# Sums of squares of the layers' norms as token columns, spread back by products with the identity

## The edit

The sums of squares become columns: the squares of 128 tokens are the stationary operand and one column of ones the moving one, so that the sum of a token stands in its own partition, and 256 tokens make a 128x2 block. Root and reciprocal work on these two columns. `spread_pair` brings them back: the column, broadcast to 128x128, is stationary and the identity moving, which puts each token's value into all partitions of a bank, and ACT copies the bank to `rstd`. The exit's spreads stand in PE's queue a few products behind the sums, the entry's behind the fold. In the mixer the four products that turned `rstd` into columns go, since the columns are there. Some places in the queues move along: the exit's second inverse is one tile earlier on DVE, and the scale of each half waits for `rstd` to be set.

```diff
@@ -299,12 +299,21 @@
 
 
+def spread_pair(kit, pe, out, columns, half):
+
+    for c in range(2):
+        at = 2 * half + c
+        last = pe.matmul(out[:, c * P:(c + 1) * P], columns[:, at:at + 1].to_broadcast([P, P]), kit.square("ident"),
+                         start=True, stop=True)
+    return last
+
+
 class Entry:
 
 
-    SUM_BANK = (5, 2)
+    SUM_BANK, SPREAD_BANK = (5, 2), 5
     FIRST_BANKS = (0, 1, 7)
...
@@ -328,6 +338,8 @@
         def scale(n):
             half, t = divmod(n, KD)
+            if t == 0:
+                dve.wait_ge(*self.leave.rstd_set(half + 1))
             if n >= 4:
...
@@ -377,12 +389,23 @@
     def act_root(self, act, half):
         act.wait_ge(*self.folded(half + 1))
-        act.activation(self.kit.rstd[:, cols(half)], self.kit.banks[self.SUM_BANK[half]][:, HALF:], ACT.Sqrt,
+        act.activation(self.kit.in_cols[:, 2 * half:2 * half + 2], self.kit.banks[self.SUM_BANK[half]][:, HALF:HALF + 2], ACT.Sqrt,
                        scale=1.0 / (32 * D), bias=self.kit.eps[:, 0:1]).then_inc(self.rooted.sem, 1)
 
     def dve_rstd(self, dve, half):
+        columns = self.kit.in_cols[:, 2 * half:2 * half + 2]
         dve.wait_ge(*self.rooted(half + 1))
-        dve.reciprocal(self.kit.rstd[:, cols(half)], self.kit.rstd[:, cols(half)]).then_inc(self.rstd_ready.sem, 1)
+        dve.reciprocal(columns, columns).then_inc(self.in_inverted.sem, 1)
+
+    def pe_spread(self, pe):
+        pe.wait_ge(*self.in_inverted(2))
+        for half in range(2):
+            last = spread_pair(self.kit, pe, self.kit.banks[self.SPREAD_BANK][:, cols(half)], self.kit.in_cols, half)
+        last.then_inc(self.in_spread.sem, 1)
+
+    def act_rstd(self, act):
+        act.wait_ge(*self.in_spread(1))
+        act.activation(self.kit.rstd[:, :], self.kit.banks[self.SPREAD_BANK][:, :], ACT.Copy).then_inc(self.rstd_ready.sem, 1)
 
...
@@ -395,8 +418,11 @@
     def pe_fold(self, pe, half):
         pe.wait_ge(*self.part_copied(half + 1))
-        pe.matmul(self.kit.banks[self.SUM_BANK[half]][:, HALF:], self.kit.square("ones"), self.partial[:, cols(half)],
-                  start=True, stop=True).then_inc(self.folded.sem, 1)
+        for c in range(2):
+            last = pe.matmul(self.kit.banks[self.SUM_BANK[half]][:, HALF + c:HALF + c + 1],
+                             self.partial[:, half * HALF + c * P:half * HALF + (c + 1) * P], self.kit.square("ones")[:, 0:1],
+                             start=True, stop=True)
+        last.then_inc(self.folded.sem, 1)
 
...
@@ -420,6 +446,8 @@
             if self.leave and n == self.leave.LATE_SUM:
                 self.leave.pe_sum(pe, 1)
+            if self.leave and n == self.leave.LATE_SUM + 2:
+                self.leave.pe_spread(pe, 1)
             if n >= self.BEHIND:
...
@@ -451,6 +480,8 @@
                 if half == 0 and leave and t == leave.LATE_ROOT:
                     leave.act_root(act, 1)
+                if half == 0 and leave and t == leave.LATE_ROOT + 2:
+                    leave.act_rstd(act, 1)
                 if half == 0 and t == 4:
...
@@ -492,6 +523,11 @@
         self.out_summed, self.out_rooted, self.inverted = (kit.mark("out_summed", 2), kit.mark("out_rooted", 2),
                                                            kit.mark("inverted", 2))
+        self.out_spread, self.rstd_set = kit.mark("out_spread", 2), kit.mark("rstd_set", 2)
+
+    def sum_columns(self, half):
+        at = (1 - half) * HALF
+        return self.kit.banks[self.SUM_BANK][:, at:at + 2]
 
...
@@ -507,7 +543,7 @@
     def act_root(self, act, half):
         act.wait_ge(*self.out_summed(half + 1))
-        act.activation(self.kit.rstd[:, cols(half)], self.kit.banks[self.SUM_BANK][:, cols(half)], ACT.Sqrt,
+        act.activation(self.kit.out_cols[:, 2 * half:2 * half + 2], self.sum_columns(half), ACT.Sqrt,
                        scale=1.0 / (D * self.factor ** 2),
...
@@ -525,9 +561,19 @@
 
     def dve_inverse(self, dve, half):
+        columns = self.kit.out_cols[:, 2 * half:2 * half + 2]
         dve.wait_ge(*self.out_rooted(half + 1))
-        dve.reciprocal(self.kit.rstd[:, cols(half)], self.kit.rstd[:, cols(half)]).then_inc(self.inverted.sem, 1)
-        dve.wait_ge(*self.inverted(half + 1))
+        dve.reciprocal(columns, columns).then_inc(self.inverted.sem, 1)
+
+    def pe_spread(self, pe, half):
+        pe.wait_ge(*self.inverted(half + 1))
+        spread_pair(self.kit, pe, self.kit.banks[self.SUM_BANK][:, cols(half)], self.kit.out_cols, half).then_inc(
+            self.out_spread.sem, 1)
+
+    def act_rstd(self, act, half):
+        act.wait_ge(*self.out_spread(half + 1))
+        act.activation(self.kit.rstd[:, cols(half)], self.kit.banks[self.SUM_BANK][:, cols(half)],
+                       ACT.Copy).then_inc(self.rstd_set.sem, 1)
 
...
@@ -537,14 +583,16 @@
 
     def pe_sum(self, pe, half):
-        out, c = self.kit.banks[self.SUM_BANK][:, cols(half)], cols(half)
+        one, n = self.kit.square("ones")[:, 0:1], len(self.ends)
         pe.wait_ge(*self.out_added(self.full - 1))
         if half:
-            pe.wait_ge(*self.out_rooted(1))
-        pe.matmul(out, self.kit.square("ones"), self.total[:, c], start=True, stop=False)
-        for i, (t, _, _) in enumerate(self.ends):
-            pe.wait_ge(*self.out_squared(self.full + half * len(self.ends) + i + 1))
-            last = pe.matmul(out, self.kit.square("ones"), self.sq[:, t % 2, c], start=False, stop=(i == len(self.ends) - 1))
+            pe.wait_ge(*self.rstd_set(1))
+        for c in range(2):
+            out, tokens = self.sum_columns(half)[:, c:c + 1], slice(half * HALF + c * P, half * HALF + (c + 1) * P)
+            pe.matmul(out, self.total[:, tokens], one, start=True, stop=False)
+            for i, (t, _, _) in enumerate(self.ends):
+                pe.wait_ge(*self.out_squared(self.full + half * n + i + 1))
+                last = pe.matmul(out, self.sq[:, t % 2, tokens], one, start=False, stop=(i == n - 1))
         last.then_inc(self.out_summed.sem, 1)
...
@@ -593,7 +643,9 @@
                 dve.tensor_tensor(x[:, t, c], x[:, t, c], self.buf[:, t], ALU.add).then_inc(self.added.sem, 1)
 
-            self.leave.dve_inverse(dve, half)
+            if half == 0:
+                self.leave.dve_inverse(dve, 0)
+            dve.wait_ge(*self.leave.rstd_set(half + 1))
             for t in range(KD):
...
@@ -2310,6 +2364,8 @@
                     if f == 1 and k == 1:
                         self.entry.pe_fold(pe, 1)
+                    if f == 1 and k == 4:
+                        self.entry.pe_spread(pe)
                 last.then_inc(kit.w_used, 1)
...
@@ -2337,6 +2393,8 @@
                 if half == 1 and k == 4:
                     self.exit.pe_sum(pe, 0)
+                if half == 1 and k == 7:
+                    self.exit.pe_spread(pe, 0)
             if half == 0:
...
@@ -2355,6 +2413,7 @@
             if f == 0:
                 self.entry.act_root(act, 1)
+                self.entry.act_rstd(act)
             if f:
...
@@ -2390,7 +2449,7 @@
                 kit.w_make_lo(dve, g0 + 4)
                 self.entry.dve_rstd(dve, 1)
-                dve.wait_ge(*self.entry.rstd_ready(2))
+                dve.wait_ge(*self.entry.rstd_ready(1))
             if f >= 2:
...
@@ -2565,14 +2624,8 @@
             if t >= 5 and t != 7:
                 pe.wait_ge(*self.drained(max(i for i in range(t) if self.RING[i] == self.RING[t]) + 1))
-            if t == 4:
-                pe.wait_ge(*self.entry.rstd_ready(2))
-                for c in range(4):
-                    last = pe.matmul(kit.banks[4][:, c:c + 1], kit.rstd[:, c * P:(c + 1) * P], ident[:, 0:1], start=True,
-                                     stop=True)
-                last.then_inc(self.columns_turned.sem, 1)
             if t == 5:
-                pe.wait_ge(*self.columns_ready(1))
+                pe.wait_ge(*self.entry.rstd_ready(1))
                 pe.wait_ge(*self.lat_squared(3))
...
@@ -2585,6 +2638,8 @@
                 if t == 3 and k == 1:
                     self.entry.pe_fold(pe, 1)
+                if t == 3 and k == 4:
+                    self.entry.pe_spread(pe)
             last.then_inc(kit.w_used, 1)
...
@@ -3111,6 +3171,7 @@
         leave.act_root(act, 0)
         kit.w_make_hi(act, e0 + 1)
+        leave.act_rstd(act, 0)
         for t in range(3):
...
@@ -3120,6 +3181,8 @@
         for t in range(3, KD):
             drain(t - 3)
+            if t == KD - 2:
+                leave.act_rstd(act, 1)
             entry.act_round(act, 0, t)
...
@@ -3182,7 +3246,7 @@
         makes = {1: e0 + 1, 4: e0 + 2, KD: g0, KD + 1: g0 + 1, KD + 2: g0 + 2, KD + 7: g0 + 3}
         leave.dve_inverse(dve, 0)
-        entry.dve_tiles(dve, {s: lambda g=g: kit.w_make_lo(dve, g) for s, g in makes.items()}, KD - 1)
+        entry.dve_tiles(dve, {s: lambda g=g: kit.w_make_lo(dve, g) for s, g in makes.items()}, KD - 2)
 
```

(24 more changed lines are left out.)

## The computation

```python
def rmsnorm(x, g):
    xf = x.astype(jnp.float32)
    y = xf * lax.rsqrt(jnp.mean(xf * xf, axis=-1, keepdims=True) + EPS)
    return (y * g.astype(jnp.float32)).astype(x.dtype)

    for i in range(DEPTH_2):
        g = norm_gains[i]
        f = swiglu(rmsnorm(h, g[0]), ffn_gate[i, 0], ffn_up[i, 0], ffn_down[i, 0])
        h = h + MACARON * rmsnorm(f, g[1])
        mix = hybrid_mixer(rmsnorm(h, g[2]), cos_m, sin_m, cos_d, sin_d, w_in[i], q_norm[i],
                           w_q_up[i], kv_norm[i], w_kv_up[i], group_out_norm[i], w_out[i])
        h = h + rmsnorm(mix, g[3])
        f = swiglu(rmsnorm(h, g[4]), ffn_gate[i, 1], ffn_up[i, 1], ffn_down[i, 1])
        h = h + MACARON * rmsnorm(f, g[5])
        gate = jax.nn.sigmoid(rmsnorm(h, g[6]) @ w_ple_gate[i])
        h = h + rmsnorm((p[i].astype(h.dtype) @ w_ple[i]) * gate, g[7])
```

## Where the time went without the edit

| what | value |
|---|---|
| time, median of 3 runs | 2960.45 us (2960.32 to 2962.74) |
| span of the profiled execution | 2954.9 us (no time of its own is listed beside it) |
| PE busy | 2833.1 us, 96% |
| DVE busy | 1557.9 us, 53% |
| ACT busy | 1138.1 us, 39% |
| the chain that ended last | PE 66%, DVE 5%, ACT 1% |
| reciprocals of the exits in that chain (`DVE rstd_at`, L529) | 1% |

### Profiler output for the unedited kernel

One profiled execution on the slowest core, in us unless ns is written; L12 is line 12 of the kernel. 1 busy time (PEld: TensorE's weight loads), 2 busy tenths in 40 slices (PEclk: granted clock), 3 DMA queues, 4 the chain that ended last, 5 costly groups with the idle time before them and its releaser, 6 DMA issues.

```text
span 2954.9 us, 42766 instructions
## 1 busy us (share of the span) xinstructions
PE 2833.1 (96%) x17332; PEld 2348.9 (79%) x17332; DVE 1557.9 (53%) x2610; ACT 1138.1 (39%) x1885; POOL 243.4 (8%) x272
## 2 busy tenths in 40 slices
PE   6999989799999999999999999999999999999997
PEld 3865889778788888878888888788888788888886
DVE  5744466554454434856644435744436865544346
ACT  4333444242342223456422324522324564422234
POOL 0000064400000000200000000000000201000001
PEclk8999999999999999999999999999999999999998
DMA  6112000022232233311232332232333301323321
GB/s 241 65 64 79 1 9 4 15 79 95 91 100 94 99 104 110 105 40 44 86 100 94 99 107 81 84 100 93 100 107 105 97 30 51 100 93 100 100 93 58
DMA packets 69779, 244.93 MB, mean 83 GB/s; under 512 B 8464, under 2 KB 10640, under 8 KB 68944
## 3 DMA queue, kind: packets, MB, share of 16 engines
q1 hardware_dynamic: 69584, 242.21, 25.0%
HBM read 234.70 MB, written 3.15 MB: 80 GB/s over the span
## 4 chain that ended last, share of the span: by engine, by line
PE 66%; DVE 5%; ACT 1%; issue 1%; DVEq 0%; ACTq 0%
PE pair L247 20%; PE pair L249 20%; PE pair L248 20%; PE pair L2630 2%; PE pair L2659 2%; DVE work_at L333 1%; PE pair L2669 1%; DVE residual L339 1%; DVE h_lo_at L344 1%; DVE rstd_at L529 1%; DVE w_lo_at L190 1%; PE pair L392 0%; ACT w_hi_at L182 0%; PE pair L547 0%; PE pair L398 0%
## 5 line engine op out<-in xcount | busy, mean ns | idle before, releaser
L247 PE MATMUL pair<-h_hi_at,w_hi_at 128*128 128x512 f32 (+1 forms) x2112 | 782.1, 370 | 26.4 <-DVE h_lo_at L344 21.7
L248 PE MATMUL pair<-h_lo_at,w_hi_at 128*128 128x512 f32 (+1 forms) x2112 | 769.5, 364 | 0.0
L249 PE MATMUL pair<-h_hi_at,w_lo_at 128*128 128x512 f32 (+1 forms) x2112 | 769.4, 364 | 0.0
L182 ACT ACTIVATE w_hi_at<-w_raw 128x1024 fp32r<-128x1024 f32 x340 | 358.7, 1057 | 873.5 <-PE pair L249 862.2
L190 DVE TENSOR_TENSOR w_lo_at<-w_raw,w_hi_at 128x1024 fp32r<-128x1024 f32 x340 | 430.2, 1265 | 311.8 <-ACT w_hi_at L182 311.7
L247 PEld LDWEIGHTS pair<-h_hi_at,w_hi_at 128*128 128x128 f32 x2112 | 400.1, 189 | 108.0 <-DVE h_lo_at L344 30.5
L248 PEld LDWEIGHTS pair<-h_lo_at,w_hi_at 128*128 128x128 f32 x2112 | 400.7, 190 | 62.6 <-issue 0.5
L249 PEld LDWEIGHTS pair<-h_hi_at,w_lo_at 128*128 128x128 f32 x2112 | 400.4, 190 | 62.8
L2384 DVE TENSOR_TENSOR work_at<-pair,rstd_at 128x512 f32<-128x512 f32 x176 | 121.3, 691 | 350.5 <-PE pair L249 350.3
L247 PE MATMUL pair<-a_hi_at,w_hi_at 128*128 128x512 f32 (+1 forms) x792 | 290.1, 366 | 0.0
L248 PE MATMUL pair<-a_lo_at,w_hi_at 128*128 128x512 f32 (+1 forms) x792 | 289.4, 365 | 0.0
(11 more groups left out here) (428 smaller groups left out, 3880.2 us busy)
## 6 DMA issues: line engine op xcount, KB each, us to landing
w_raw<-in_weights SPq DMA_DIRECT2D x431, 512.0 KB, 3.4
residual<-in_x SPq DMA_DIRECT2D x1, 2048.0 KB, 10.6
cos_sin_at<-rope_table SPq DMA_DIRECT2D x2, 1024.0 KB, 4.8
by_sin_at<-delta_at SPq DMA_DIRECT2D x32, 64.0 KB, 2.0
by_sin_at<-kd_at SPq DMA_DIRECT2D x32, 64.0 KB, 2.0
out<-residual SPq DMA_DIRECT2D x16, 128.0 KB, 1.7
q_wide<-in_ctx SPq DMA_DIRECT2D x1, 1024.0 KB, 12.9
rope_table<-zb SPq DMA_DIRECT2D x1, 1024.0 KB, 4.2
```

The costliest lines, as they stand in the source:

```text
L182: eng.activation(self.w_hi[:, g % self.split].rearrange("p k n -> p (k n)"), self.w_raw[:, slot], ACT.Copy).then_inc(self.w_hi_ready, 1)
L247: pe.matmul(out, sh, mh, start=start, stop=False)
L248: pe.matmul(out, sh, ml, start=False, stop=False)
L249: return pe.matmul(out, sl, mh, start=False, stop=stop)
```

## A guess before measuring

PE was taken as never free in the GEMMs, its slack capping the gain at boundaries from a shorter DVE chain. Boundaries -9.7 us plus entries +4.8 us gave -4.9 us: 2955.5 us, range 2947 to 2964.

## Timing with the edit

The edit hardly moved the run time (+0.21%).

| | before | after |
|---|---|---|
| time, median | 2959.14 us (2956.33 to 2962.74, 12 runs) | 2965.18 us (2962.30 to 2968.50, 12 runs) |
| ratio after to before | | 1.0021, 95% interval 1.0013 to 1.0029 |
| span of the profiled execution | 2954.9 us | 2962.3 us (its own time 2964.08 us) |
| PE busy | 2833.1 us | 2848.0 us |
| DVE busy | 1557.9 us | 1507.3 us |

A forecast was written before the change was run, and what follows sets the result against it.

The forecast's parts named there:

- The entries' +4.8 us: Entry spreads in full GEMMs: 8 x 0.8 = +6.4 us, less 2 x 0.79 us of turned columns that go.
- The boundaries' -9.7 us: Sublayer boundaries: -1.3 us at four mixer boundaries, -0.5 at two PLE entries, -2.0 out of PLE, -1.5 at the end.
- its slack of 2.6 us out of the mixer: Mixer boundaries: PE's slack 2.6 us, less 0.5 left over, less 0.8 added, gives -1.3 us at each of four.
- Out of PLE and at the end the forecasts: Out of PLE -2.0 us, with its clock; at the end -1.5 us, both inverses being in the chain there.
- Into PLE 0.5 us was forecast: At each of two entries to PLE, -0.5 us, -1.0 us together; PE's slack there was 1.9 us of 29.
- the second half's reciprocal goes almost whole from DVE's chain: Each sublayer's exit: the second 128x256 reciprocal of 1.75 us goes almost whole, 1.6 us off DVE's chain.
- exchanging the first half's root and reciprocal for root, reciprocal, spread and copy: Each exit: 0.47 + 1.75 us exchanged for two small operations, a spread and a copy, estimated 1.2 us; 1.0 us gained.
- The count of the new products: On PE: eight passes (0.8 us) per exit spread and per entry spread; sums and folds cost about the same as columns.
- The 0.79 us: Time of four one-column fp32 products, eight passes, on PE, from which a pass was taken as 0.1 us.
- The way to a slower kernel that was named: PE waits some 0.5 us at 24 spreads for late root and reciprocal: 12 us, 2967 us; slower by over 0.2%: 0.15.

## Review

### Why the prediction was wrong

The prediction was 5 us faster, by a sum of 9.7 us that the boundaries between sublayers give and 4.8 us that the entries' spreads cost; the kernel became 6 us slower (2965.18 against 2959.14 us, ratio 1.0021, 1.0013 to 1.0029). The main cause is that the exits' values came back to DVE too late to gain anything (0.0 us), so that the entries' cost of 5 us was left. The two terms were measured apart:

1. The entries' +4.8 us came out. With the entries alone changed the kernel took 2963.73 us, 5.2 us over the kernel before (3 to 9 us by the 95% interval). They had nothing to gain: among PE's waits in the kernel before there is none for their reciprocals, and each entry now has a spread that holds PE for 1.01 us in the middle of a full GEMM. With these spreads made twice (1.91 us each) another 7.1 us came on top (2 to 12 us by the intervals), for 7.2 us of added PE time.
2. The boundaries' -9.7 us is the term that failed: it was 0.0. With the exits alone changed the kernel took 2958.58 against 2958.51 us (ratio 1.0001, 0.9992 to 1.0010). What was missing is that the values came back late to DVE. With the same exits, ACT's copies put ahead of the rounding of weights, and in PLE the spread ahead of a batch of sums, the kernel took 2952.16 us against 2958.43 (ratio 0.9979, 0.9970 to 0.9987): the order in the queues alone was worth some 6 us. The same moves in the whole change took it to 2958.67 us, level with the kernel before.

Point by point:

- That PE is nearly full at the boundaries, and that its slack of 2.6 us out of the mixer leaves a gain of some 1.3 us there, was right once the values came early. With the exits alone and early, that stretch became 1.5 us shorter, though it held 1.2 us of new products (two spreads of 0.45 us, two sums 0.15 us longer), and PE's idle time in it fell from 2.6 to 0.7 us. Into the mixer it was 1.9 us. Out of PLE and at the end the forecasts were too large even so: 2.0 and 1.5 us were forecast, 0.3 and 0.6 came. Into PLE 0.5 us was forecast and 0.9 came, but there the granted clock fell to 0.50 for a while before and not in this trace. (All this is from one trace, that of the fastest run, 2948.70 us.)
- That the second half's reciprocal goes almost whole from DVE's chain held at the boundaries before and after the mixer: the value was there as DVE came to it at three of these four, and 0.7 us late at one. Into PLE and out of it, it didn't hold. Into PLE, PE came to the spread 3.6 us after the reciprocal was done, behind products and a batch of sums, and DVE waited 2.68 us; out of PLE DVE waited 3.38 us in the first layer. Both are more than the reciprocal of 1.75 us that it was spared.
- That exchanging the first half's root and reciprocal for root, reciprocal, spread and copy gains 1.0 us was the step that failed first. It was priced as a sum of durations, 1.2 us; but it is a way of five handovers, from PE's sums to ACT, DVE, PE, ACT and DVE, and each step stands in its engine's queue behind other work. Out of the mixer, root start to first scale took 2.30 us before, 3.76 us after, and 2.40 us with the copy moved ahead of the weights; into the mixer and PLE 2.30 us before, 2.60 to 2.88 us after and 2.04 us with the copy moved; only out of PLE and at the end was it 1.68 us, a gain of 0.6 us. A root of 262 ns and a reciprocal of 165 ns were as small as was thought, and root, reciprocal, spread and copy together are 1.25 us (0.26, 0.17, 0.45 and 0.37); what was left out is, out of the mixer, 0.75 us until PE's queue came to the spread, and 1.4 us in which ACT, in its order, stood at and worked on a rounding of weights before the copy.
- The count of the new products was too low: 0.8 us for an entry's spread, and nothing for sums and folds. Counted from the first weight load to the next product's: entry spreads 8 x 1.01 us, folds 16 x 0.12 us more, sums of the exits 16 x 0.15 us more, exit spreads 16 x 0.45 us, less 2 x 1.00 us of turned columns; 17.6 us in all, where the prediction had 11.2 (6.4 for the entries, 6.4 for the exits inside the boundaries' sum, less 1.6). The 0.79 us from which it took 0.1 us a pass is a piece of the chain; counted as here, those four products held PE for 1.00 us. How much of this reached the time isn't shown: the entries' part of the count, 8.0 us, lies inside their measured 3 to 9 us, as the forecast 4.8 does.
- The way to a slower kernel that was named, PE standing still at each spread until root and reciprocal come, didn't happen: PE waited so once, for 0.6 us. It was the other way round, DVE waited for PE and ACT, 26.1 us at 11 places. That this way was priced at 2967 us, close to the measured time, is chance.

The Trainium skill ("ScalarE: Activation LUTs", section "Rules for kernel authors") budgets some 0.3 us for an ACTIVATE besides 0.83 ns an element. The trace is near it for the root, 262 ns on two columns and 473 ns on 256, and below it for the copy, 367 ns on 256 columns. By the trace, ACT's part of the exit, a small root and then a copy of 367 ns, is 0.63 us where it was 0.47: the change made it longer, not shorter.

What stays open: how the remaining cost in PLE divides between the late spread and the clock that falls there. Moving the spread as well as the copies took the whole change from 2960.96 to 2958.67 us, 2 us by the medians, within both intervals; in single traces it is 0.5 to 0.9 us in each layer where the clock is alike, and a fall of the clock to 0.50 is 1.3 to 1.7 us.

### What to carry to other kernels

Before a small operation is shortened by moving its second half to the engine that limits, ask of each place whether anyone waits for it: where nobody does (here the entries), the new products are pure cost. Where someone does, price the way and not the work: count the handovers, and look in each engine's queue for what stands ahead of the step: here copies behind a rounding of weights of 1.06 us, and a spread behind a batch of sums, gave back all that the smaller reciprocals saved. The two kinds of place are best changed and measured apart: here one was worth +5 us and the other -6 us.

### What the runs showed of the hardware

A product in fp32 with one moving column is no cheaper than one with 128: a sum of 128 tokens into one column held PE for 0.22 us (two passes) and a spread of 128 columns too (0.45 us for two products); the 256-column products that two such sums replaced took 0.33 to 0.45 us. So making the result narrow saved PE nothing here: two one-column products, each with its 128 tokens loaded as weights, took 0.45 us. The reciprocal's time shrinks with its columns (1753 ns for 256, 165 ns for 2), the root's on ACT much less (473 and 262 ns).
